# Griffin-style encoder block on eight cores: orders written out per iteration, decay zeroed at block heads in place of the mask product, all low slab halves on VectorE

**Profiler page.** One profiled execution on the slowest core, in us unless ns is written; L12 is line 12 of the kernel. 1 busy time (PEld: TensorE's weight loads), 2 busy tenths in 40 slices (PEclk: granted clock), 3 DMA queues, 4 the chain that ended last, 5 costly groups with the idle time before them and its releaser, 6 DMA issues. The chain is left out here.

```text
span 512.4 us, 6356 instructions; the slowest of 8 cores (503.5 to 512.4 us)
## 1 busy us (share of the span) xinstructions
PE 463.0 (90%) x2460; PEld 390.1 (76%) x2460; DVE 353.8 (69%) x432; ACT 304.9 (59%) x379; POOL 94.6 (18%) x89
## 2 busy tenths in 40 slices
PE   4899997799989999998999999979999999588565
PEld 2789885678768899886789998857899988466454
DVE  4667677859938954296599444873993567899782
ACT  4475456946894865175848532857486238876621
POOL 2004040410023004000310220004003101636000
PEclk9999999899999999999899999998999999999679
DMA  8902529631761112108412121192120213987201
GB/s 204 334 10 53 186 75 278 178 97 44 183 228 49 43 41 70 62 6 248 158 48 57 28 89 43 44 293 79 44 80 4 89 41 88 311 282 298 90 0 42
DMA packets 17468, 58.87 MB, mean 115 GB/s; under 512 B 2749, under 2 KB 2749, under 8 KB 17438
## 3 DMA queue, kind: packets, MB, share of 16 engines
q1 hardware_dynamic: 14482, 51.98, 31.9%
q0 software_dynamic: 2800, 6.40, 5.1%
q10 hardware_dynamic: 156, 0.08, 0.1%
HBM read 53.87 MB, written 0.72 MB: 107 GB/s over the span
## 5 line engine op out<-in xcount | busy, mean ns | idle before, releaser
L745 DVE TENSOR_TENSOR w_lo<-w_lo_f,w_hi 128x1024 fp32r<-128x1024 f32 (+2 forms) x73 | 93.0, 1294 | 24.7 <-ACT w_hi L394 24.4
L394 ACT ACTIVATE w_hi<-w_lo_f 128x1024 fp32r<-128x1024 f32 (+2 forms) x81 | 82.3, 1046 | 21.5 <-DMA w_lo_f<-in_slabs 20.9
L1216 PE MATMUL ps_x<-w_lo,h_hi 128*128 128x256 f32 x192 | 54.3, 283 | 0.0
L1217 PE MATMUL ps_x<-w_hi,h_lo 128*128 128x256 f32 x192 | 54.3, 283 | 0.0
L1215 PE MATMUL ps_x<-w_hi,h_hi 128*128 128x256 f32 x192 | 54.3, 283 | 0.0
L1152 PE MATMUL ps_a<-h_hi,w_hi 128*128 128x512 f32 x128 | 40.7, 400 | 3.3 <-DVE w_lo L745 3.3
L930 DVE TENSOR_REDUCE mx<-ps_s 128x1 f32<-128x1024 f32 x16 | 19.5, 1220 | 34.7 <-PE ps_s L1244 34.6
L558 ACT ACTIVATE probs<-ps_s,ngm 128x1024 f32<-128x1024 f32 x16 | 17.9, 1116 | 39.9 <-DVE ngm L932 39.8
L1152 PE MATMUL ps_b<-h_hi,w_hi 128*128 128x512 f32 x128 | 40.7, 399 | 0.0
L1152 PE MATMUL ps_a<-h_lo,w_hi 128*128 128x512 f32 x128 | 39.6, 390 | 0.0
L1152 PE MATMUL ps_b<-h_lo,w_hi 128*128 128x512 f32 x128 | 39.6, 390 | 0.0
(11 more groups left out here) (257 smaller groups left out, 1098.8 us busy)
## 6 DMA issues: line engine op xcount, KB each, us to landing
w_lo_f<-in_slabs SPq DMA_DIRECT2D x78, 512.0 KB, 6.0
k_hi<-k_hi POOLq DMA_DIRECT2D x16, 256.0 KB, 6.4
h_lo_f<-in_slabs SPq DMA_DIRECT2D x4, 1024.0 KB, 8.5
xc<-in_x SPq DMA_DIRECT2D x2, 512.0 KB, 6.2
p_t_f<-in_x SPq DMA_DIRECT2D x2, 512.0 KB, 15.1
merge<-in_b_merge POOLq DMA_DIRECT2D x2, 512.0 KB, 9.3
w_lo_f<-in_slabs SPq DMA_DIRECT2D x2, 408.0 KB, 8.7
xpad<-in_x SPq DMA_DIRECT2D x1, 512.0 KB, 5.9
```

The source lines that it names most:

```text
L394: nc.scalar.activation(w_hi[:, m % RING_HI, 0:width(m)], w_lo_f[:, m % RING_LO, 0:width(m)], ACT.Copy).then_inc(s_whi, 1)
L745: nc.vector.tensor_tensor(w_lo[:, m % RING_LO, 0:width(m)], w_lo_f[:, m % RING_LO, 0:width(m)], w_hi[:, m % RING_HI, 0:width(m)].bitcast(f ...
L1216: mm(dst, h_hi[:, kt, tok], wlo[:, cols], start=False, stop=False)
L1217: last = mm(dst, h_lo[:, kt, tok], whi[:, cols], start=False, stop=(kt == KT - 1))
```

**Timings so far.**

- three timed runs, us: 512.36, 513.96, 515.6 (median 513.96)
- the profiled execution, us: 514.36
- its span on the slowest core (core 5), us: 512.4
- spans of the others, us: 503.5 to 510.2
- mean granted TensorE clock of core 5: 0.968 of full speed

**Computes.**

```python
h = rms_norm(x, pre_norm_w)
z = einsum('bsd,de->bse', h, w_in) + b_in
q, k, v, f_logit, gate_a, x_r, gate_r, mg_a, mg_r = split_columns(z)
log_f = log_sigmoid(f_logit)
y_a = forgetting_attention(q, k, v, log_f)        # softmax(q.k/sqrt(Dh) + c_t - c_s), c = cumsum(log f), causal
y_a = (y_a * silu(gate_a)) @ w_branch_a

xc = causal_depthwise_conv(x_r, conv_w, conv_b)   # 4 taps
r = sigmoid(xc @ rg_wa + rg_ba)                   # 16 blocks of 64
i = sigmoid(xc @ rg_wx + rg_bx)
a = exp(-8 * r * softplus(-lambda))
u = sqrt(1 - a^2) * (i * xc)
h_t = a_t * h_{t-1} + u_t                         # recurrence over the frames
y_r = (h * silu(gate_r)) @ w_branch_r

m = sigmoid(mg_a) * y_a + sigmoid(mg_r) * y_r
x = x + rms_norm(m @ w_out, post_norm_w)
```

**Modification.** It has four parts.

1. Order. The loops and the helpers `hi_until`, `lo_until`, `after`, `gates_rest` are gone. Every engine's block is now a list of small named steps, one call per step. On TensorE a tile, a chunk, a quarter of the values, a set of turns and a P·V can be cut in pieces: P·V and the turns come in halves of four tiles (`pv(u, g)`, `turn_probs(u, g)`), and other work stands between the pieces. On ScalarE and VectorE the slab halves stand singly among the rest. Waits follow: `s_pv` counts halves, `k_hi` has a semaphore per head, `half` waits for `s_ua`.
2. The mask product (L379) is dropped. In its place `decay_cut` multiplies seven columns of the decay, those at frames 128, 256 to 896, by `valid` of the frame before each: the state that a pad tile leaves is multiplied by zero at the head of the next tile.
3. `POOL_LO` is empty: VectorE makes the low halves of all slabs.
4. The copies of `k_hi` to the other partitions are sent from ScalarE's queue, one per head (`keys_other_half`), no longer from GpSimd's. On SyncE the loads are listed one by one; the loads of w_out stand later among the last slabs, and x_own and post_w earlier. At the start the second tile of x is loaded ahead of the first slab, and the gate weights of block 0 are the first thing that GpSimd sends.

```diff
-POOL_LO_START = [3, 4]
-POOL_LO = POOL_LO_START + [FIRST[job] for job in (("wr", 3), ("wr", 5), ("wa", 1), ("wa", 3), ("wa", 5), ("wr", KT - 1))]
+POOL_LO_START = []
+POOL_LO = []
...
-                def keys_other_half(i):
-                    pool.wait_ge(s_khi, 2 * i + 2)
-                    pool.dma_start(k_hi[HD:P, 0, :].bitcast(f32), k_hi[0:HD, 0, :].bitcast(f32)).then_inc(s_kdup, 16)
-                    pool.dma_start(k_hi[0:HD, 1, :].bitcast(f32), k_hi[HD:P, 1, :].bitcast(f32)).then_inc(s_kdup, 16)
...
+                def keys_other_half(i, h):
+                    rows, to = slice(h * HD, (h + 1) * HD), slice((1 - h) * HD, (2 - h) * HD)
+                    act.wait_ge(s_khi, 2 * i + h + 1)
+                    act.dma_start(k_hi[to, h, :].bitcast(f32), k_hi[rows, h, :].bitcast(f32)).then_inc(s_kdup[h], 16)
...
-                    nc.gpsimd.tensor_tensor(i_t[:, :], i_t[:, :], xc[:, :], ALU.mult).then_inc(s_ix, 1)
-                    pool.wait_ge(s_ix, 2 * i + 1)
-                    nc.gpsimd.tensor_tensor(i_t[:, :], i_t[:, :], valid_b[:, :], ALU.mult).then_inc(s_ix, 1)
...
+                def decay_cut(i):
+                    if i == 0:
+                        dve.wait_ge(s_validb, 16)
+                    dve.wait_ge(s_rg, 4 * i + 1)
+                    nc.vector.tensor_tensor(a_t[:, P:SEQ:P], a_t[:, P:SEQ:P], valid_b[:, P - 1:SEQ - 1:P], ALU.mult).then_inc(s_rg, 1)
...
+                def pv(u, g):
...
+                    pe.wait_ge(s_plo, 2 * u + g + 1)
+                    for t in range(4 * g, 4 * g + 4):
...
-                x_squares(0)
-                x_root(0)
-                hi_until(0)
+                x_squares(0)
+                x_squares(1)
+                gate_w_hi(0)
+                slab_hi("v", 0, 0)
+                x_root(0)
+                x_root(1)
```

More of the change, by code:

```diff
@@ L1133, in _ @@
+                out_rstd()
+                out_added(0)
+                out_added(1)
             @block.tensor
@@ L1220, in values @@
-                    if k < PAIRS - 1:
+                    if side == 0 and part == 0:
+                        if k == 0 or k == 1:
+                            pe.wait_ge(s_plo, 4 * [i for i in FILL2 if FILL2[i] == ("v", quarter)][0] - 1 + k)
+                        else:
+                            pe.wait_ge(s_vlo, quarter * PAIRS + k - 1)
+                    t = v_pair(k).start + side
+                    dst = v_bank(k)[:, side * cut:(side + 1) * cut]
+                    tok = slice(t * P, (t + 1) * P)
@@ new lines, in values @@
+                    whi, wlo = slab(n + part)
+                    for kt in range(part * tiles, (part + 1) * tiles):
+                        cols = slice((kt % tiles) * cut, (kt % tiles + 1) * cut)
+                        mm(dst, h_hi[:, kt, tok], whi[:, cols], start=(kt == 0), stop=False)
+                        mm(dst, h_hi[:, kt, tok], wlo[:, cols], start=False, stop=False)
+                        last = mm(dst, h_lo[:, kt, tok], whi[:, cols], start=False, stop=(kt == KT - 1))
+                    if k == PAIRS - 1 and side == 1:
+                        last.then_inc(s_used, 1)
+                    elif side == 1 and part == 1:
@@ L1245, in scores, with turn_probs @@
                     last.then_inc(s_s, 1)
[L1247 removed]
+                def turn_probs(u, g):
                     pe.wait_ge(s_norm, u + 1)
[L1249 to L1255 removed]
@@ new lines, in turn_probs @@
+                    last_fill = FILL2[u // 2]
+                    if u % 2 == 0 and last_fill[0] == "v":
+                        pe.wait_ge(s_vlo, (last_fill[1] + 1) * PAIRS - 1 + g)
+                    elif u % 2 == 0 and g == 0:
+                        chunk_read(last_fill)
+                    for t in range(4):
+                        b = 4 * g + t
+                        last = nc.tensor.transpose(turned_bank(g)[:, t * P:(t + 1) * P], probs[:, b * P:(b + 1) * P], ident[:, :])
+                    last.then_inc(s_pt, 1)
@@ new lines, in _ @@
+                pv(9, 1)
+                scores(10)
+                chunk("mr", 0, 4, 8)
+                tile_part("xr", 6, 0, 4)
+                turn_probs(10, 0)
+                turn_probs(10, 1)
+                scores(11)
+                tile_part("xr", 6, 4, 8)
+                tile_part("k", 6, 0, 4)
+                turn_probs(11, 0)
+                pv(10, 0)
+                pv(10, 1)
+                turn_probs(11, 1)
+                tile_part("k", 6, 4, 8)
+                values(3, 0, 0, 0)
@@ L1450, in lay_out @@
+                w_out(1, 6, 8)
 def lay_out(inputs):
```

2171 lines of the change are left out of this document (1480 added, 691 removed).

**Predicted.** TensorE was taken as the bound nearly everywhere, VectorE in 439 to 488, then a serial end. 514.4 + 2 (start) - 9 (middle) - 9 (tail) - 1.5 (end) = 496.9, 497 predicted, range 488 to 509.

**After the run.** Change in run time: -3.6%.

The changed kernel takes 495.23 us, the median of four runs (493.99 to 497.96), beside 514.02 for the kernel before in the same job: a ratio of 0.9642, 95% interval 0.9592 to 0.9693, or 18.8 us less. Every ratio in this document is to the kernel before, run beside the kernel in question, and leaves out executions in which the cores of one die showed a clearly lower granted clock than the others.

A forecast was written before the change was run, and what follows sets the result against it.

The forecast's parts named there:

- start +2: 0 to 104 us: later first turn of x, less waits that go away, costs 2 us net, from 0 to +6.
- middle -9: 104 to 439 us: interleaved TensorE work removes slab waits and half-speed time, 9 us won, from -13 to 0.
- tail -9: 439 us on: VectorE freed from GpSimd's holding and the scan split, 9 us won, from -3 to -14.
- end -1.5: Serial end: merge ahead of w_out lows -2, lows pacing the output product +1, final chain -0.5.
- the net of +3.5: Start: first turn about 17.0 instead of 10.27, +6.7, less most of TensorE's 4.0 us idle behind it.
- the key copies, costed at nothing: Key-tile halves sent from ScalarE's queue: same two transfers, landing covered by xr and value products before scores, 0 us.
- 12.8 us had been put down as available: Middle: 7.8 us of TensorE idle time plus 5.0 of half-speed time could be won; seven tenths were taken.
- 44.7 - 10.5 held + 7.0: VectorE's tail work: 44.7 us busy, less 10.5 held by GpSimd, plus 7.0 for six slabs taken over.
- the stretch scaled to that sum by today's share: Tail: VectorE's 37.9 us at its present 0.91 share makes the 49 us stretch 41.6, so -7.4.
- where I had -1.6: Tail: starting the last block's scan ahead of six slabs breaks up the 6.54 us wait at 478.26, -1.6.
- Cost VectorE 2.3 us beside values that run unhindered: Start: two slab lows moved to VectorE take 2.3 us, hidden beside the values, so nothing added.
- the third rival: Twelve added table loads make ScalarE the bound: all 15.4 us show, middle wins nothing, 521 us; chance 0.07.

The follow-up runs named there:

- experiment 5: Changed kernel with block 0's gate-weight halves moved behind slab k 0: 0.955; with the first two roots also ahead of the first value slab's halves: 0.9506.
- Experiment 7: Changed kernel with gate weights late and roots first, plus the first key tile's two other-half copies sent early from ScalarE's queue: 0.9498, without them 0.951.
- experiment 4: Kernel before with the second head's P·V in blocks 3 and 5 moved behind the first chunk (q 1, ma 1): 0.9843.
- experiment 2: Kernel before with the decay cut and the tail's six lows on VectorE, the start's two lows left on GpSimd: 1.0028.
- these two edits in the old order: Kernel before with the decay cut for the mask product and all slab lows on VectorE, order unchanged: 1.0145.
- experiment 3: Kernel before with decay cut, six tail lows on VectorE and VectorE's new tail order (scan split, two w_out lows ahead of the merge): 0.9962.

**Why the prediction was right, and where its steps were not.**

**The sum.** 497.0 predicted, 495.2 measured: start +2 against -0.7, middle -9 against -5.9, tail -9 against -7.9, end -1.5 against -1.7. The likeliest case came in, with terms that missed both ways by up to 3.1 us, so that the sum is nearer than its terms is luck. So is part of the middle: up to the last mr 1 product the forecast has -7, the slowest cores -6.6 and the median core -2.2, and the tail's -9 stands beside -7.9 and -10.8.

**Start.** The mechanism is as worked out: ScalarE waited 5.45 us for the gate weights, the first turn came at 17.78 (forecast about 17.0), and experiment 5 shows the wait's price by taking it away. The step that failed is the net of +3.5: the values ended only 2.1 later, as TensorE's own three waits behind the first turn went away (1.1 us is left of 4.0) and with them 2.4 us of products at twice the usual step (28 of them before, 15 now). Another term is missing from the sum. In the kernel before TensorE waited for ScalarE ahead of a gate product of block 0:

```profile
89.99 0.50 PE L1284 MATMUL ps_s<-xc_hi,gw_hi 128*128 128x512 f32 x1 [2.47 <-ACT xpad L530]
```

In the changed kernel 0.58 is left of it, and of the wait at 101.81, of which I took 1.7, all 2.65 went. A step failed the other way: the key copies, costed at nothing, ended a wait of 2.75 us at the first scores (0.67 to 5.51 on the eight cores). Experiment 7 shows that the copy is not the only thing late there, and seven cores of the kernel before wait 2.1 to 2.8 us at the same scores, so the true cost of that step is small.

**Middle.** That the row of eight slabs makes the waits, with the half-speed time behind them, is shown by experiment 4: 12.8 us had been put down as available, and one P.V moved in two blocks won 8 in the time and 4.7 in the rows of the mean core. Whether the six slots or the DMA engines' rate set that cycle is open. The waits for low halves in the middle went away in the changed kernel. The term came out at 5.9 for two reasons. TensorE's clock fell elsewhere (below, about 2.7 us; without it the term would be -8.6 by an estimate), and that is this one execution, the longest of the four, and not the kernel. And the wait at the gates of block 1 grew from 0.35 to 0.96. What was mis-sized in my working was the exchange: I had counted the moved work (2.7 us) as equal to the wait, and the run has 4.6 and 3.8 us for 1.1 us moved on the slowest core, 2.4 a row on the mean of eight.

**Tail.** Its length was right, its reasons half so. The sum on VectorE, "44.7 - 10.5 held + 7.0", is 41.2, and experiment 2 measures 41.5. The step that failed is the next one, the stretch scaled to that sum by today's share: with these two edits in the old order the tail is 50.1 instead of 49.1 on the slowest core and 49.0 to 49.5 instead of 48.9 on the median one. The medians of eight cores, in us:

| kernel | tail |
|---|---|
| before | 48.9 |
| cut alone | 46.1 |
| cut and the tail's six lows on VectorE | 49.0 |
| the same with VectorE's order of the scan and of two w_out lows | 47.8 |
| changed kernel | 38.1 |
| changed kernel, mask product back | 38.1 |
| changed kernel, lows back on GpSimd | 41.5 |
| changed kernel, scan in one piece | 43.3 |

In the old order the lows on VectorE cost 2.9 us of tail beside the cut alone, and in the new order they save 3.4. So the gain is the order's, and in the tail the placing of the lows pays only inside it. Holding is real (nearly 10 us). That a held VectorE had time for it in the old order, and that a low half on GpSimd is one that VectorE need not queue, would explain the difference, but this is argued and not shown. The wait of 6.54 was indeed the scan in one piece: broken up, 2.58 remained, and put together again the tail is 5.2 us longer, where I had -1.6.

**The start's two slabs.** "Cost VectorE 2.3 us beside values that run unhindered" holds for the new order alone, where the low of xr 0 stands ahead of the softplus chain. In the old order they cost 6 us (experiment 2). So of the 18.8 us the order is worth more than all: the edits alone are +1.45%, the order takes 0.9642 / 1.0145, or 5%.

**Table loads and the dropped product.** Twelve more loads, 15.1 us on ScalarE, and no new wait of over 0.7 us in the middle: the third rival is out. (By its own sum it would have been slower than the kernel before from seven loads on the path, not nine: 8.5 of 15.4 us.) A load starts right behind the work before it (14.63, where a slab half ends at 14.61) and its function at once behind the load (14.63 + 1.28 = 15.91, start at 15.92), so the twelve cost their own duration and no drain. The Trainium skill (ScalarE: Activation LUTs, What ACT_TABLE_LOAD costs) has about 2.66 us for a switch; by it the twelve would be 32 us by an estimate, where the busy times have 15.1; the measurement decides. The dropped product, costed at nothing, is worth about 2 us in the old order (0.9955 alone) and is not resolved in the new one.

**End.** The merge wait went from 3.56 to 1.60, and experiment 3 has the same 1.60 with two w_out lows moved behind the merge and TensorE's and ScalarE's orders as before.

**To carry to other kernels.**

Where a ring of slots feeds the bound engine, no row of work should use slabs faster than a load, a high and a low half bring the next: one item of 1.1 us set into a row of eight was worth about 4 us on the slowest core and 2.4 on the mean of eight, a good part of it clock. Moving an operation to another engine is costed by where it lands in that engine's queue and what stands ahead of it there, not by the engine's total, and it should be tried alone in the old order before it is credited with a gain. An early operation on an engine's queue that waits for a small DMA delays all behind it, so it belongs where the engine is sure to find its data. And the slowest core of a trace is one of eight: a stretch of two kernels is compared on all of them, as here the slowest cores hid most of a difference of 3.4 us and showed 8.4 where the mean of eight has 4.7.

**What was not expected of the hardware.**

In the profiled execution of the changed kernel the four cores of one die had a granted clock of about 0.8 for some 15 us around block 3, between the two levels (1.2 GHz would be 0.5), though TensorE was busy throughout. It is no mixture of the two: in windows of 1 us core 1 has 0.81 in each from 249 to 263. The other die stood at 1.00 meanwhile, and none of the six variants of the changed kernel has it in its trace. Stretches of 15 us on the slowest core, and of 10 on its neighbour core 2 (columns PE, PEld, DVE, ACT, POOL busy, then PEclk, DMA share, GB/s):

```profile
248.00:263.00 15.00, 15.00 (x63) 12.37 (x62) 12.99 (x16) 7.68 (x8) 2.26 (x4) 0.82 0.28 97
```

```profile
235.00:245.00 10.00, 10.00 (x51) 8.24 (x51) 7.09 (x10) 7.88 (x10) 2.57 (x1) 1.00 0.91 259
245.00:255.00 10.00, 10.00 (x45) 8.33 (x43) 8.80 (x12) 8.76 (x10) 0.00 (x0) 0.85 0.31 98
```

At 0.82 over 15 us that is about 2.7 us. TensorE had not idled ahead of it, so it is not the fall that follows a wait elsewhere in these traces; its cause stays open.

A small DMA sent among large loads lands late. In the changed kernel the gate weights' 32 KB took 7.7 to 8.4 us at the start, where their median over the run is 2.5, and the 256 KB copies of the first key tile, sent at 92 to 94, took 8.0 and 8.4, where the median is 5.8; the DMA engines were 0.94 busy over 4 to 13 and 1.00 over 92 to 100.

And how long a VectorE instruction is held does not depend on its own size. GpSimd and VectorE in the kernel with the lows back on GpSimd, in the timeline:

```profile
452.97 2.44 POOL L437 TENSOR_TENSOR w_lo<-w_lo_f,w_hi 128x1024 fp32r<-128x1024 f32 x1 [0.91 <-ACT w_hi L533]
```

```profile
453.07 2.37 DVE L1242 TENSOR_TENSOR xc_hi_f<-xc_hi_f,valid_b 128x7 f32<-128x7 f32 x1
```

Seven columns that begin 0.10 behind GpSimd's low half end 0.03 behind its end. The Trainium skill (SBUF — State Buffer, SBUF: two separate sides) has the lock of the port pair last for a whole instruction; these rows agree.
